# Strassen's scheme for the MLP down products, chunks of 1024, weight blocks in a ring through HBM, squared relu on ScalarE

**Profiler page.** How to read it: one execution, slowest core, us unless ns; L and a number is a source line. 1 busy time by engine, 2 the same in 40 slices (tenths; PEclk the granted TensorE clock), 3 DMA queues, 4 the chain that set the end, 5 groups by cost and what they waited for, 6 DMA issues and landing times.

```text
span 1337.0 us, 24715 instructions; the slowest of 8 cores (1333.4 to 1337.0 us)
## 1 busy us (share of the span) xinstructions
PE 1306.2 (98%) x7252; PEld 670.5 (50%) x7252; DVE 842.1 (63%) x1375; ACT 393.1 (29%) x883; POOL 306.5 (23%) x376
## 2 busy tenths in 40 slices
PE   5999999999999999999999999999999999999997
PEld 3766554445454545454444444454445444444564
DVE  4898655555555555558778777555555555555677
ACT  6764311111111113552222236411111111111155
POOL 4620141202020203342312112530202020211033
PEclk9999999999999999999999999999999999999999
DMA  8640062303040402453303124840303030311024
GB/s 251 228 154 7 21 194 76 96 32 115 13 127 1 126 1 75 101 121 101 127 17 111 48 57 79 167 143 31 126 1 127 0 127 18 109 43 53 1 112 174
DMA packets 68208, 117.38 MB, mean 88 GB/s; under 512 B 41898, under 2 KB 42154, under 8 KB 68084
## 3 DMA queue, kind: packets, MB, share of 16 engines
q1 hardware_dynamic: 68084, 115.79, 28.9%
HBM read 96.52 MB, written 9.79 MB: 80 GB/s over the span
## 4 chain that ended last, share of the span: by engine, by line
PE 96%; DVE 1%; ACT 1%; issue 1%; DMA 0%; POOL 0%; DVEq 0%; SPq 0%; ACTq 0%; POOLq 0%
PE ps L774 37%; PE ps L786 37%; PE ps L822 13%; PE ps L833 5%; PE ps L749 1%; PE ps L728 1%; PE ps L762 1%; DVE X L1043 1%; ACT junk L860 1%; DMA X<-xin 0%; PE ps L797 0%; DVE yo L1092 0%; PE ps L698 0%; POOL h L1106 0%; PE ps L730 0%
## 5 line engine op out<-in xcount | busy, mean ns | idle before, releaser
L774 PE MATMUL ps<-hT,W 128*128 128x512 bf16 (+2 forms) x2816 | 547.6, 341 | 0.5
L786 PE MATMUL ps<-W,aT 128*128 128x512 bf16 x2304 | 546.0, 379 | 1.2 <-DVE X L1043 0.6
L1043 DVE TENSOR_TENSOR X<-ps,X 128x512 f32<-128x512 f32 x720 | 466.5, 683 | 21.4 <-PE ps L786 17.6
L1024 DVE TENSOR_TENSOR aT<-ps,r 128x512 bf16<-128x512 f32 (+2 forms) x352 | 207.3, 593 | 379.0 <-ACT r L903 371.1
L774 PEld LDWEIGHTS ps<-hT,W 128*128 128x128 bf16 x2816 | 275.1, 98 | 238.7 <-issue 0.6
L903 ACT ACTIVATE r<-ps 128x512 f32<-128x512 f32 (+2 forms) x352 | 181.3, 520 | 717.4 <-PE ps L774 664.5
L786 PEld LDWEIGHTS ps<-W,aT 128*128 128x128 bf16 x2304 | 224.7, 98 | 254.8 <-issue 3.0
L1157 POOL TENSOR_SCALAR W<-stage,gcolsb 128x512 bf16<-128x512 f32 x120 | 82.3, 702 | 494.7 <-PE ps L774 399.9
L822 PE MATMUL ps<-hT,W 128*128 128x512 bf16 (+2 forms) x960 | 193.2, 358 | 0.2
L822 PEld LDWEIGHTS ps<-hT,W 128*128 128x128 bf16 x960 | 93.5, 98 | 95.4 <-issue 2.2
L1123 POOL TENSOR_SCALAR hb<-X,rs 128x1024 bf16<-128x1024 f32 (+1 forms) x56 | 63.9, 1144 | 172.0 <-ACT rs L867 149.6
(11 more groups left out here) (70 smaller groups left out, 368.9 us busy)
## 6 DMA issues: line engine op xcount, KB each, us to landing
stage<-wst SPq DMA_DIRECT2D x152, 512.0 KB, 4.1
X<-xin SPq DMA_DIRECT2D x18, 512.0 KB, 9.4
y<-yo SPq DMA_DIRECT2D x18, 512.0 KB, 2.8
X<-wst SPq DMA_DIRECT2D x8, 512.0 KB, 7.5
wpf<-w_pool SPq DMA_DIRECT2D x2, 512.0 KB, 10.5
hT<-hb SPq DMA_TRANSPOSE x37, 3.1
gb0b<-gb SPq DMA_DIRECT2D x1, 512.0 KB, 14.2
gfinb<-gfin SPq DMA_DIRECT2D x1, 512.0 KB, 6.1
```

Source lines behind the costliest of these rows:

```text
L774: mm = e.matmul(bank(kp)[:, 0:n], w_up_of(ci % 2)[:, d, fb * 128:(fb + 1) * 128], hT[:, d, c0:c0 + n], start=d == 0, stop=d == 7)
L786: mm = e.matmul(bank(kp)[0:R, :], aT[it % 2][:, fb, off:off + R], w_down_of(ci % 2)[:, fb, dh * 512:(dh + 1) * 512], start=fb == 0, stop=f ...
L1024: e.tensor_tensor(out=aT[it % 2][:, fb, 0:n], in0=bank(kp)[:, 0:n], in1=r_sb[kr % 2][:, 0:n], op=ALU.mult).then_inc(dve_ps, 1)
L1043: e.tensor_tensor(out=x, in0=bank(kp)[0:R, :], in1=x, op=ALU.add).then_inc(dve_ps, 1)
```

**Timings so far.**

| | us |
|---|---|
| all runs | 1338.06 and 1604.06 (median 1471.06) |
| the profiled execution: its time | 1338.54 |
| its span | 1337.0 |
| TensorE matmul busy | 1306.2 (98%) |
| VectorE busy | 842.1 (63%) |
| ScalarE busy | 393.1 (29%) |
| GpSimd busy | 306.5 (23%) |
| chain that ended last, TensorE's share | 96% |
| share held by the up products (L774), and by the down products (L786) | 37% and 37% |

**Reference program.**

```python
def rmsnorm(x, g):
    xf = x.astype(jnp.float32)
    y = xf * lax.rsqrt(jnp.mean(xf * xf, axis=-1, keepdims=True) + EPS)
    return (y * g.astype(jnp.float32)).astype(x.dtype)

def sqrelu_mlp(h, w_up, w_down):            # (n,1024) @ (1024,4096), then @ (4096,1024)
    a = jax.nn.relu(h @ w_up)
    return (a * a) @ w_down

def conv_mixer(h, hist, w_conv_in, conv_w, w_conv_out):
    z = h @ w_conv_in                        # (n,1024) @ (1024,3072)
    b, c, v = jnp.split(z, 3, axis=-1)
    u = c * v
    ...                                      # causal depthwise convolution of width 3
    return (b * y) @ w_conv_out, uf[:, -(CONV_WIDTH - 1):]

def trunk(x, ...):
    for i in range(2):
        h = rmsnorm(x, norm_mix[i])
        if i % 2 == 0:
            dx, new_pool = pool_mixer(h, pool_hist, pos0, w_pool, pool_scale)
        else:
            dx, new_conv = conv_mixer(h, conv_hist, w_conv_in, conv_w, w_conv_out)
        x = x + dx
        x = x + sqrelu_mlp(rmsnorm(x, norm_mlp[i]), w_up[i], w_down[i])
    return rmsnorm(x, norm_final), new_pool, new_conv
```

**Patch.**

- An MLP chunk is 1024 hidden columns wide (`sup`), except the first two chunks of layer 0, which stay as they were: 2 + 3 chunks, 4 of the convolution, 4 of layer 1. Every iteration of a `sup` chunk is a pair of tiles, so an up product is 256 columns wide (two of them share a bank and one relu), where it was 512.
- Of a pair of tiles, two halves of the hidden chunk and two halves of the output the eight block products (four matmuls of 512 columns each) become seven. VectorE makes four sums of blocks of `aT` per iteration; seven products go to `X` through two shared banks and one of their own. A product that goes on in a shared bank waits until the one before it was added to `X`.
- GpSimd makes the seven combinations of down weights once per chunk, writes them to `wmix` in HBM (3.5 MB a chunk), and they are read back into a ring of 14 blocks of 512 KB, which also holds the up and convolution weights. Seven `sup` chunks take this way.
- The squared relu is made by ScalarE alone (relu into one float32 buffer, then square into `aT`).
- The convolution state is loaded and stored transposed, without transposes on TensorE; buffers are laid over one another; the hand-set orders of the later stages are dropped, and twelve steps of weight preparation are put in the first stage.

```diff
-CHUNKS = [("mlp", 0, q) for q in range(8)] + [("conv", 0, q) for q in range(4)] + [("mlp", 1, q) for q in range(8)]
+CHUNKS = [("mlp", 0, 0), ("mlp", 0, 1)] + [("sup", 0, q) for q in range(1, 4)]
+CHUNKS += [("conv", 0, q) for q in range(4)] + [("sup", 1, q) for q in range(4)]
+B11, T1, T2, B21, T3, B22, T4 = range(7)
...
-        its += [(ci, g) for g in [s] + (HALVES if ci == len(CHUNKS) - 1 else [0, 1, 2, 3])]
+        its += [(ci, g) for g in [s] + (HALVES if CHUNKS[ci][0] == "sup" else [0, 1, 2, 3])]
...
 def merged(a, b):
...
+    upto = [(k + 1) * len(b) // len(a) for k in range(len(a))]
+    if len(a) == 8 and b and b[0][0] == "product":
+        upto = [0, 0, 1, 3, 3, 5, 7, 7]
     for k, step in enumerate(a):
         out.append(step)
-        out += b[k * len(b) // len(a):(k + 1) * len(b) // len(a)]
+        out += b[upto[k - 1] if k else 0:upto[k]]
...
+            if s[0] == "product":
+                by = s[:2] + ({B11: T4, T1: B22, B21: B21}[s[2]],)
+            emptied.append((who == "A", due("av" if who == "A" else "dv", by, n_by[who])))
...
+    def product_to(it, m):
+        lo, hi = GRP[ITS[it][1]]
+        return {B11: (lo, 0), B21: (lo, 0), T2: (lo, 1), B22: (lo, 1), T1: (hi, 1), T3: (hi, 1), T4: (hi, 0)}[m]
...
+            elif kind == "product":          # TensorE
...
+                kb = C.before["bk", s[:2] + ({T2: B11, T3: B11, T4: B11, B22: T1}.get(m, m),)]
+                if opens_bank(s):
+                    wait_bank(kb)
+                else:
+                    e.wait_ge(dve_ps, due("dv", s[:2] + ({T2: B11, T3: T2, T4: T3, B22: T1}[m],)))
+                for k in range(4):
+                    mm = e.matmul(bank(kb), sup_operand(it, m)[:, k, :], w_mix_of(ci, m)[:, k, :],
+                                  start=opens_bank(s) and k == 0,
+                                  stop=k == 3, skip_group_check=not opens_bank(s))
...
             elif kind == "up":               # ScalarE
...
-                e.activation(out=r_sb[kr % 2][:, 0:n], in_=bank(kp)[:, 0:n], func=AF.Relu).then_inc(act_relu, 1)
+                if squared[0]:
+                    e.wait_ge(act_ps, squared[0])
+                squared[0] = due("av", s)
+                w = n if CHUNKS[ITS[it][0]][0] == "mlp" or n == 258 else 512
+                e.activation(out=relu[:, 0:w], in_=bank(kb)[:, 0:w], func=AF.Relu).then_inc(act_relu, 1)
...
+                e.wait_ge(act_relu, C.before["relu", s] + 1)
+                e.activation(out=o, in_=z, func=AF.Square).then_inc(act_ps, 1)
...
-            elif kind == "up":               # VectorE
...
-                e.tensor_tensor(out=aT[it % 2][:, fb, 0:n], in0=bank(kp)[:, 0:n], in1=r_sb[kr % 2][:, 0:n],
-                                op=ALU.mult).then_inc(dve_ps, 1)
+            elif kind == "sums":
+                it = s[1]
+                a = a_sup(it)
+                lo1, hi1, lo2, hi2 = a[:, 0:4, 0:128], a[:, 4:8, 0:128], a[:, 0:4, 128:256], a[:, 4:8, 128:256]
+                n = C.before["sm", s]
+                e.wait_ge(act_ps, due("av", first_half(it)[-1]))
+                e.tensor_tensor(out=a_sum(it, 1), in0=lo2, in1=hi2, op=ALU.add).then_inc(dve_sum, 1)
+                e.tensor_tensor(out=a_sum(it, 3), in0=lo1, in1=lo2, op=ALU.subtract).then_inc(dve_sum, 1)
+                e.wait_ge(dve_sum, n + 1)
+                e.tensor_tensor(out=a_sum(it, 2), in0=a_sum(it, 1), in1=lo1, op=ALU.subtract).then_inc(dve_sum, 1)
+                e.wait_ge(dve_sum, n + 3)
+                e.tensor_tensor(out=lo2, in0=hi1, in1=a_sum(it, 2), op=ALU.subtract).then_inc(dve_sum, 1)
+            elif kind == "product":
...
+                x = X[:, t, dh * 512:(dh + 1) * 512]
+                e.tensor_tensor(out=x, in0=bank(kb), in1=x, op=ALU.add).then_inc(dve_ps, 1)
...
+            elif kind == "prep":             # GpSimd: 10 operations of 512 elements, four times per sup chunk
...
+            elif kind == "prep_out":         # SyncE
+                ci, j = s[1:]
+                e.wait_ge(pool_w, due("w", ("prep", ci, j, 2)))
+                e.dma_start(out=wmix[SUPS.index(ci), :, :, j * 512:(j + 1) * 512].rearrange("m p c -> p m c"),
+                            in_=outb).then_inc(out_mix, 16)
+            elif kind == "fetch":
+                ci, m = s[1:]
+                if m == B11:
+                    e.wait_ge(out_mix, 16 * due("po", ("prep_out", ci, 3)))
+                wait_slot(e, (ci, ("d", m)))
+                e.dma_start(out=slot_view((ci, ("d", m))), in_=wmix[SUPS.index(ci), m]
+                            ).then_inc(in_slot[slot_of[ci, ("d", m)]], 16)
```

More of the change, by code:

```diff
@@ L35 @@
 NBAND = 2184
-CHUNKS = [("mlp", 0, q) for q in range(8)] + [("conv", 0, q) for q in range(4)] + [("mlp", 1, q) for q in range(8)]
+CHUNKS = [("mlp", 0, 0), ("mlp", 0, 1)] + [("sup", 0, q) for q in range(1, 4)]
+CHUNKS += [("conv", 0, q) for q in range(4)] + [("sup", 1, q) for q in range(4)]
+FIRST_SUP = 2
+LAST_SUP0 = 4
+FIRST_CONV, LAST_CONV = 5, 8
+SUPS = [ci for ci, c in enumerate(CHUNKS) if c[0] == "sup"]
+B11, T1, T2, B21, T3, B22, T4 = range(7)
+PRODUCTS = [B11, T1, T2, B21, T3, B22, T4]
 POOL_ORDER = list(range(8)) + [HALO] + list(range(8, 18))
@@ L84, in merged, with freed_by, __init__ @@
     out = []
+    upto = [(k + 1) * len(b) // len(a) for k in range(len(a))]
+    if len(a) == 8 and b and b[0][0] == "product":
+        upto = [0, 0, 1, 3, 3, 5, 7, 7]
     for k, step in enumerate(a):
         out.append(step)
-        out += b[k * len(b) // len(a):(k + 1) * len(b) // len(a)]
+        out += b[upto[k - 1] if k else 0:upto[k]]
     return out
+def freed_by(step):
+    kind = step[0]
+    if kind not in ("up", "product", "cin", "cout", "down_halo") or step[1] != last_it(ITS[step[1]][0]):
+        return []
+    ci = ITS[step[1]][0]
+    if kind == "up" and CHUNKS[ci][0] == "sup":
+        return [(ci, ("u", step[2]))]
+    if kind == "product":
+        return [(ci, ("d", step[2]))]
+    if kind == "cin" and step[2] == 1:
+        return [(ci, ("s", x)) for x in range(3)]
+    if kind == "cout" and step[2:] == (15, 1):
+        return [(ci, ("o", 0))]
+    if kind == "up" and step[2] == 3:
+        return [(ci, ("p", b)) for b in range(2)]
+    if kind == "down_halo":
+        return [(ci, ("p", b)) for b in range(2, 4)]
+    return []
+class Plan:
+    def __init__(self):
+        self.seq = []
+        self.slot = {(ci, ("p", b)): 4 * ci + b for ci in range(2) for b in range(4)}
+        self.after = {}
+        self.conv_slots = []
+        self.out_slots = []
 def plan():
-    seq = []
+    P = Plan()
+    seq = P.seq
     first_its = [e for e in ITS if e[0] < 2]
@@ L112, in plan, with staged_items, block_of, place @@
     turned = set()
-    count = {"hb": 0, "slot": 0}
-    loads = []
-    loaded = {0, 1}
+    count = {"hb": 0, "slot": 0, "next": 0}
+    free = []
+    staging = []
+    fetching = []
+    placed = set()
+    def staged_items(ci, part=None):
+        kind = CHUNKS[ci][0]
+        if kind == "conv":
+            return [(3, ("piece", ci, k)) for k in range(8)]
+        if part is None:
+            return [(4, ("piece", ci, k)) for k in range(8)]
+        return [(3, ("prep", ci, part, n)) for n in range(3)] + [(1, ("prep_out", ci, part))]
+    for ci in SUPS[:3]:
+        if ci > FIRST_SUP:
+            for j in range(4):
+                staging += staged_items(ci, j)
+        staging += staged_items(ci)
+    c = FIRST_CONV
+    staging += staged_items(c) + staged_items(c + 1) + staged_items(SUPS[3], 0) + staged_items(c + 2)
+    staging += staged_items(SUPS[3], 1) + staged_items(SUPS[3], 2) + staged_items(c + 3) + staged_items(SUPS[3], 3)
+    staging += staged_items(SUPS[3])
+    for ci in SUPS[4:]:
+        for j in range(4):
+            staging += staged_items(ci, j)
+        staging += staged_items(ci)
+    for ci in SUPS:
+        fetching += [("fetch", ci, m) for m in PRODUCTS]
+    def block_of(step):
+        kind, ci = step[:2]
+        if kind == "fetch":
+            return (ci, ("d", step[2]))
+        if CHUNKS[ci][0] == "sup":
+            return (ci, ("u", step[2] // 2))
+        return (ci, ("s", step[2] // 2) if step[2] < 6 else ("o", 0))
+    def place(step):
+        if step[0] not in ("piece", "fetch"):
+            return True
+        b = block_of(step)
+        if b in P.slot:
+            return True
+        if not free:
+            return False
+        P.slot[b], P.after[b] = free.pop(0)
+        return True
+    def stage_one():
+        gap, step = staging[0]
+        if not place(step):
+            return False
+        staging.pop(0)
+        seq.append(step)
+        placed.add(step)
+        count["next"] = max(count["slot"], count["next"]) + gap
+        return True
+    def fetch_one():
+        step = fetching[0]
+        if ("prep_out", step[1], 3) not in placed or ("piece", step[1], 7) not in placed or not place(step):
+            return False
+        fetching.pop(0)
+        seq.append(step)
+        placed.add(step)
```

(121 more changed lines are left out.)

526 lines of the change are left out of this document (317 added, 209 removed), and 3 rows, old and new, of the table LETTERS.

**Forecast.** The prediction took TensorE to bound the kernel (98% busy, 96% of the chain): 49 us less matmul work gives 1290 us, plus 5 us of bank stalls and 5 us for first stage and chunk changes, 1300 us; range 1284 to 1335.

**Effect.** New time over old: 1.0729, so slower.

The kernel got slower. Its median is 1446.13 us (1427.82 to 1468.78 in 11 runs) against 1338.37 us of the kernel before; the ratio is 1.0729, with a 95% interval of 1.0693 to 1.0766. (The ratio uses undisturbed runs only, which is why it isn't the quotient of the two medians.) The forecast was 1300 us, with a range up to 1335.

The account below looks back on a forecast made before the run.

Parts of the forecast that it names:

- TensorE bounds the kernel, and its work falls by 49 us: Matmuls of the changed chunks: 63 products fewer (-54.5 us), narrower up groups +6, halo +1, transposes -2; 1290 us.
- The shared bank stalls TensorE by 0.1 us per iteration, 5 us in all: Second up step: VectorE frees its bank after 4.4 us, TensorE has 4.3 us of work; about 5 us over 56 iterations.
- A stall costs what it lasts: Bank stalls in 56 iterations: counted at their own length, 1.4 us each as some 80 us, at nearly full clock.
- The first stage and the chunk changes cost 5 us: First stage, with extra GpSimd work, and chunk changes, with late ring blocks: 5 us added together.
- The strongest way to no gain: Sums at full 0.69 us stall each iteration about 1.4 us for the shared bank: near 1370 us; no separate chance.
- Taking the square from VectorE and adding HBM traffic give nothing by themselves: VectorE's square and HBM transfers: they free or load engines off the chain of waits, so no term was counted.
- the 1290 us that the matmuls alone should take: Whole kernel: predicted time after TensorE's 49 us saving, before 5 us of bank stalls and 5 us elsewhere.

**Why the prediction was wrong.**

**The main cause of the 7.3%: the order of VectorE's work keeps a PSUM bank closed.** The four sums of an iteration (one iteration is one pair of row tiles in one chunk) wait for the last squared relu, and two product additions that were ready by then or soon after stand behind them in VectorE's queue. The next iteration's second up step needs the bank that the second of these additions empties. With the sums moved behind those additions and nothing else changed, the ratio to the kernel before went from 1.0729 to 1.0121 (1.0099 to 1.0143): the slowest core's stretches of the MLP of layer 0 and of layer 1 became 16 and 63 us shorter.

Point by point:

- *TensorE bounds the kernel, and its work falls by 49 us.* The price of the matmuls was right. Four up steps of 1.74 us (sixteen matmuls of 256 columns each) and seven products of 0.87 make 13.05 us; where nothing stalls, iterations came at 13.03 us, in place of 13.84 (eight stretches of 1.73) before. The stretch of layer 0 took 379.3 us before; with 27 products less (0.865 us each), 96 up groups dearer by 0.03 us and 1 us for the halo it should take 360. In one run with the sums moved and GpSimd's preparation cut to 16 columns it took 360.8.
- *The shared bank stalls TensorE by 0.1 us per iteration, 5 us in all.* This is the step that failed. The prediction found the right bank, the right queue and the right 4.3 us of matmuls that TensorE has to do meanwhile, and put the chain through relu, square, four sums and two additions at 4.4 us. It measured 4.70 us with GpSimd at rest. Relu and square with their hand-overs took 1.74 us, about 0.1 more than the terms of the sum; the four sums took 1.54 us and not 1.40, since the fourth started 0.52 us after the third and not 0.34; the two additions took 1.42 us and not 1.30, with the hand-over back to TensorE, which had no term. That is 0.36 us of stall per iteration (13.39 against 13.03), some 20 us in 56 iterations (an estimate).
- *The same step took the sums' duration as fixed.* They read two operands from SBUF while GpSimd reads and writes weights there. In those iterations the sums took up to 1.48 us instead of 0.43, the stall grew to 3.5 us, and iterations of layer 1 took up to 17.8 us. With GpSimd's preparation cut to 16 columns in all Strassen chunks but the first, at equal transfers, the means of the four sums went from between 530 and 580 ns to between 419 and 435 ns, and the ratio to 1.0395: the stretches of the two MLPs became 43 us shorter, so about half of the 80 us is this hindrance, with the clock that it cost. It costs this much only while the additions stand behind the sums: with the sums moved and the hindrance left in, the four sums still averaged 515 to 563 ns and the ratio was 1.0121. The Trainium skill, "SBUF — State Buffer", section "SBUF: two separate sides", states that VectorE with two SBUF inputs and a GpSimd operation that reads SBUF take a shared port pair as an "exclusive lock", so that the later one waits for the whole of the other's instruction. The trace agrees in kind: a sum that began 0.06 us after a GpSimd operation of 1.27 us ended 0.27 us after it, and GpSimd's casts grew from 0.62 to 0.79 us in turn.
- *A stall costs what it lasts* (1.4 us in each of 56 iterations were counted as some 80 us). Here the long ones cost more. After an idle time of 2.96 us the granted clock was 0.50 of full speed and sixteen matmuls took 3.43 us; after 0.21 us it stayed at 1.00 and they took 1.91. The Trainium skill, "TensorE: Matmul & The Clock Gate", section "What's actually happening", says that a gate sets the array's clock by how busy it has been, at 1.2 or 2.4 GHz. By that rule the saved matmuls should partly come back as slow ones, and the trace agrees: TensorE's busy time was 1297 us, and 1276 with the sums moved, for the same matmuls.
- *The first stage and the chunk changes cost 5 us.* The second miss: the first stage (up to the third chunk) lost 31 us, 25 of them idle time of TensorE and 6 in a longer busy time. The preparation of the first Strassen chunk stands in GpSimd's queue, three of its four parts wait there for staged weights (6.6, 6.9 and 13.8 us), and the casts that TensorE's transposes need stand behind (21.7 us of waits). With the preparation taken out of this stage these waits were gone. It has no better place among those tried: behind the pooling stage these waits vanish but TensorE waits 31.0 us for the ring's first blocks, and with the up blocks first 50 us for the read-back. The start of layer 1 adds 9.6 us of waits for ring blocks.
- *The strongest way to no gain: sums at their full 0.69 us, stalls of 1.4 us, 1370 us.* This named the mechanism and gave it too small a weight. What made the sums long was not their rate but GpSimd, and only in some iterations. That the order cost about 80 us, as this rival had it, is a coincidence of different terms: some 43 us by GpSimd's work, the 0.36 us of every iteration, and the last chunk, where six iterations took 14.8 us on average instead of 13.39 since final normalisations stood ahead of the additions too (13.03 with the sums moved). The first stage's 31 us came on top.
- *Taking the square from VectorE and adding HBM traffic give nothing by themselves.* VectorE's busy time fell from 842 to 750 us and bought nothing, as said. With 169 MB moved instead of 117 MB, one run with the sums moved and little work on GpSimd took 1340.66 us, about the 1338.76 us of the kernel before. No run puts the square back on VectorE, so it stays open how much of the 4.70 us chain comes from making relu and square one after the other on ScalarE.

The account from the 1290 us that the matmuls alone should take: the kernel with the sums moved spans 1352.5 us, 62 above it, of which 34 are the first stage and 4 layer 0; layer 1 has 24 (ring waits of 9.4 us, a wait of 4.3 ahead of the last products, clock) and was not taken apart further. The order of the sums adds 77 more, to 1429.2.

**What to carry to other kernels.**

When a shorter computation needs a buffer to be held across several steps, list for that buffer who frees it and everything that stands ahead of the freeing instruction in that engine's queue; a margin of a tenth of a microsecond is no margin. Work that waits for a late input belongs behind work that is ready and frees something. And an operation whose time was read while another engine rested must be priced again for the time when that engine works on the same memory; moving preparation to an idle engine isn't free if it stands ahead of small casts on which the bottleneck waits.

**What the runs showed of the hardware.**

- A VectorE sum of two bf16 SBUF tensors (128x512) took 0.43 us, one every 0.34 us (0.52 where it read the result of the sum before it), and up to 1.48 us beside GpSimd operations; additions with one operand in PSUM kept 0.69 us beside the same operations.
- GpSimd: `tensor_tensor` of 128x512 float32 took 1.27 us, the cast of 128x512 to bf16 0.62 (0.79 beside the sums).
- Eight matmuls of 256 columns started 0.88 us before the next group, and two such groups cost next to nothing over one of 512: 1.74 us against 1.73.
- All eight cores ran dense matmuls at a granted clock of 0.996 to 0.999 in the profiled execution of the kernel before; in the kernel after, the clock was 1.00 after an idle time of 0.21 us and 0.50 after one of 2.96 us.
- Reading 49 blocks of 512 KB back from HBM took 5.4 us each in the median, and a wait of TensorE for it (50.0 us) stood only in the kernel that cast the up pieces ahead of the preparation.
